# A decoder trunk on one core: zeros ahead of the first products, one product for the bias rows, and a new order around the second scan

## The chip, the cores and the metric

One core of a Trainium2 chip runs the whole kernel. The metric is device time in microseconds, the median of several runs. TensorE multiplies, VectorE and ScalarE move and combine, GpSimd does a few elementwise steps, SyncE (SP) issues all DMAs.

## The reference

One layer of a decoder trunk, sequence 256, width 1024. Four head groups of width 256 work side by side on one projected stream: S5 (a diagonal complex state space model), mLSTM (matrix memory), RWKV-7, and attention with a relative bias (one block at this length). Their normed outputs are concatenated and projected; then come cross-attention into 256 memory tokens and a SwiGLU feed-forward of 2816.

```python
x = x + rms(mix(rms(x)))        # S5 | mLSTM | RWKV-7 | MoBA, then the output projection
x = x + rms(xattn(rms(x), mem)) # keys and values from mem, 256 tokens, 4 heads
x = x + rms(swiglu(rms(x)))     # d_ff 2816
# S5: x_t = a x_(t-1) + B u_t (complex, diagonal); MoBA: softmax(q k + bias[bucket(i-j)]) v
```

## The kernel before

All weights are float32 and are split on the chip into a rounded part ("high", by ScalarE, L370) and a remainder ("rest", by VectorE or GpSimd, L376), so that a product is three passes (`mm3`, L397). Weights arrive in slots of 1 MB, numbered n, in a ring of two places at first; each slot is two halves, numbered i = 2n and 2n + 1. SP refills a place when both rests of its earlier slot are done (L1038).

Each engine runs an order written out by hand; `pe_open`, `wait_full` and `moved` tie a PSUM bank's filling to its eviction, and `free_of` names the semaphore that an eviction raises. So everything depends on where a step stands in its engine's list.

*Start.* TensorE first makes the relative bias: for each head h one product of a broadcast column of `rel` (33 rows) with a one-hot table (33 x 384) into bank 4 + h, the same row on all 128 partitions (L645). ScalarE copies them to E (L1230), SP stores E to `rel_scratch` in DRAM behind slot 5 (L1041), and behind slot 9 loads it back skewed, one column further on each partition, as the bias tile Bz (L1045). Then rw_wag and half of rw_k are projected (L648), and x's sum of squares follows (L650); ScalarE takes its root, and VectorE scales the projections with it (L1672).

*RWKV.* From kk, k, v and the decays, VectorE makes KR, Bh and Kh (L1772). Eight products A0 to A7, one per chunk and head, go to banks 4 to 7 in turn (L707); L0 and L1 go to banks 4 and 5 (L716), `rw_bkt` to bank 3. VectorE evicts the eight A with a mask (L1795). Then come mb_q and levels 1 to 5 of an inversion by doubling: level_p (L524), level_x (L537), masks by GpSimd (L1106), evictions by ScalarE and updates by VectorE (L1812).

*S5.* In four quarters q: s5_in on TensorE (L506), evicted by ScalarE; GpSimd rotates (L1080); VectorE scans (L1784); GpSimd rotates back (L1096); s5_out on TensorE (L514).

*Memory.* After mb_v, the last projection of x, h_split is filled with the normed memory's high part (ScalarE, L1339) and rest (VectorE, `mem_rest`, L1851, first tiles 0 to 3, then 4 to 7), on which the semaphore h_rest counts 3 and 4. wkv0 is the first product on it; its first half (half 24) needs tiles 0 to 3, its second (half 25) tiles 4 to 7 (L500).

*mLSTM's row maxima.* `m_row0` and `m_row1` spread a row of 4 heads over 128 partitions by a product with `head_sel`, 4 rows deep (L755), ahead of mb_v; VectorE adds them to E (L1872), ScalarE takes the exponent, and ml_weight (L1888) evicts the qk products with it. s5_in(6) and s5_in(7) go to the banks of qk2 and qk3.

*Order of VectorE there* (L1872 to L1908): the eight bias steps, rest 24, mem_rest 0 to 3, level_update(3), scan(1), mem_rest 4 to 7, rest 25, ml_weight 0 and 1, rest 26, mem_keys(0), level_update(4), rest 27, scan(2), ml_weight 2 and 3, and so on. GpSimd's order is at L1116.

*End of the S5 path.* VectorE makes z5y, three gelu steps to s5_arg, mem_keys(3) and rest 32 (L1984 to L1996). Half 32 is the first of values_low (L829).

Of the kernel before, what the change touches and what calls it, by code (L numbers as in the profile page):

```python
# [86 lines left out]
def trunk_kernel(nc, x_t, x_rows, mem_t, consts_d, params_d, weights_d, gains_d, rel_scratch, out):  # L87
    ctx = ExitStack()
    with ctx:
# [45 lines left out]
        def prm(name, rows=P):  # L135
            a, b = PARAM[name]
            return par[0:rows, a:b]
# [103 lines left out]
        def cols(n):  # L241
# [19 lines left out]
            rw_bonus rw_ysq s5_z gn_done xn_ready x_prob first_in xres_in gain_in rel_stored  # L261
# [131 lines left out]
        def _(pe):  # L393
# [34 lines left out]
            def split_values(n, name, b, act, parts=(0, 1)):  # L428

                o = v3((pe_open(pe, name, b) if 0 in parts else bank[b])[:, :], 256)  # L430
                for j in parts:
                    i = 2 * n + j
                    wait_rest(pe, i)
                    for m in range(2):
                        for k in range(4):
                            kt = 4 * j + k
                            last = mm3(o[:, m, :], [x[:, kt, m * P:(m + 1) * P] for x in act],
                                       [x[:, k, :] for x in split_half(i)], m + kt == 0, kt == KD - 1)
                    used(last, i, name if j else None)
# [202 lines left out]

            pe.wait_ge(S["first_in"], 16)
            pe.wait_ge(S["onehot_in"], 16)
            for h in range(NH):  # L645
                o = pe_open(pe, f"rel{h}", 4 + h)
                mm(o[:, 0:384], prm("rel", 33)[:, h:h + 1].to_broadcast([33, P]), const("onehot", 33)).then_inc(full[4 + h], 1)
# [59 lines left out]
            for c in range(NC):  # L707
                for h in range(NH):
                    i = c * NH + h
                    r, j = at(h)  # L710
                    b = 4 + i % 4
                    o = v4(pe_open(pe, f"A{i}", b)[:, :], 2, P)
                    kr = KR[r, :, j, c * P:(c + 1) * P]
                    mm(o[:, 0], Bh[r, j, c * P:(c + 1) * P], kr)
                    mm(o[:, 1], Kh[r, j, c * P:(c + 1) * P], kr).then_inc(full[b], 1)
# [9 lines left out]
            o = v4(pe_open(pe, "rw_bkt", 3)[:, :], 2, P)  # L725
# [3 lines left out]
            last.then_inc(full[3], 1)  # L729
# [25 lines left out]
            for m in range(2):  # L755
                b = 1 + m
                o = v3(pe_open(pe, f"m_row{m}", b)[:, :], T)
                for e in range(2):
                    h = 2 * m + e
                    last = mm(o[:, e, :], const("head_sel", NH)[:, h * P:(h + 1) * P], rows[2][0:NH, :])  # L760
                last.then_inc(full[b], 1)
            split_values(11, "mb_v", 0, h_split)
# [241 lines left out]
        def _(sp):  # L1004
# [7 lines left out]
            for n in range(1, NSLOTS):  # L1012
# [28 lines left out]
                if n == 5:  # L1041
                    for h in range(NH):
                        moved(sp, f"rel{h}")
                    sp.dma_start(rel_scratch.ap(), E_).then_inc(S["rel_stored"], 16)
                if n == 9:  # L1045
                    sp.wait_ge(S["rel_stored"], 16)
                    sp.wait_ge(S["rw_tilde"], 4)
                    skew = bass.AP(rel_scratch, P - 1, [[NH * 384 - 1, P], [384, NH], [1, T]])
                    sp.dma_start(Bz, skew).then_inc(S["rel_in"], 16)
# [8 lines left out]
        def _(pool):  # L1058
# [37 lines left out]
            def rotate_back(q):  # L1096

                cq, sq = cos[:, 2 * q:2 * q + 2, :], sin[:, 2 * q:2 * q + 2, :]
                pool.wait_ge(S["scanned"], q + 1)
                if q > 0:  # L1100
                    pool.wait_ge(S["s5_out_used"], q)
                for x, (a_, b_) in enumerate(((cq, t1), (sq, t2), (cq, t2), (sq, t1))):
                    last = g.tensor_tensor(pr[:, x], a_, b_, ALU.mult)  # L1103
                last.then_inc(S["rotated_back"], 1)
# [20 lines left out]
            rotate_back(1)  # L1125
            rotate(2)
            level_mask(5)
# [10 lines left out]
        def _(act):  # L1138
# [91 lines left out]
            for h in range(NH):  # L1230
                o = wait_full(act, f"rel{h}")
                a.activation(E[:, h, :], o[:, 0:384], ACT.Copy).then_inc(free_of(f"rel{h}"), 1)
# [351 lines left out]
        def _(dve):  # L1584
# [287 lines left out]
            for m in range(2):  # L1872
# [6 lines left out]
                last.then_inc(free_of(f"m_row{m}"), 1)  # L1879
            rests(H_WKV + 1)  # L1880
# [3 lines left out]
            scan(1)  # L1884
# [10 lines left out]
            rests(H_WKV + 2)  # L1895
# [99 lines left out]
            mem_keys(3)  # L1995
            rests(H_WKV + 9)  # L1996
# [342 lines left out]
```

## Time and profile before

| | us |
|---|---|
| median of 3 runs | 497.18 (497.12 to 499.23) |
| profiled execution | 499.94 |
| its span, first to last instruction | 498.2 |
| TensorE, VectorE, ScalarE, GpSimd busy | 479.7, 380.2, 258.8, 165.1 |

A profile is of one execution. Engine columns say how long an engine had an instruction under way, not how fast it was; TensorE's pace is read from the number of products in a stretch. In a timeline, the bracket behind a row says how long the engine was idle before it, and what released it.

### The profile page before, as it was taken

Reading aid. Unit: us, or ns where it says so; the run is one execution under the profiler, and the core shown is the slowest. Engines: PE = TensorE matmul, PEld = TensorE weight load, DVE = VectorE, ACT = ScalarE, POOL = GpSimd, SP = SyncE. Lnnn points to the kernel's source line nnn. Section 1 sums busy time; section 2 is a strip of 40 time slices with the busy share of each in tenths; the row PEclk is TensorE's granted clock in tenths of the full one; section 3 lists DMA queues with packets and bytes.
Section 4 is the critical chain, followed back from the end, with each engine's and each line's share of the span. In section 5 each row is a group of like instructions: output and inputs, shape, how many; then the busy total and the mean of one; then the engine's idle time right before and its main releaser. Section 6 shows DMA issues by size and latency. Waiting matters only on the chain.

```text
span 498.2 us, 8805 instructions
## 1 busy us (share of the span) xinstructions
PE 479.7 (96%) x3630; PEld 429.2 (86%) x3630; DVE 380.2 (76%) x466; ACT 258.8 (52%) x423; POOL 165.1 (33%) x99
## 2 busy tenths in 40 slices
PE   5999999999799999999999999999999999999995
PEld 3999898988689677888998887999999999988884
DVE  3799999888769868789544846899999999962134
ACT  5778884417133235668737746544444444443332
POOL 0004427793975520000000000434443334443450
PEclk9999999989799999999999999999999999999999
DMA  7885229220222223255653352265545555445502
GB/s 266 331 305 206 97 86 338 86 86 3 84 87 86 86 84 131 124 180 220 234 170 127 121 217 80 91 239 178 204 181 178 190 199 197 170 168 197 220 7 85
DMA packets 12693, 78.95 MB, mean 158 GB/s; under 512 B 1484, under 2 KB 2157, under 8 KB 4077
## 3 DMA queue, kind: packets, MB, share of 16 engines
q1 hardware_dynamic: 12652, 78.38, 43.7%
q8 instruction: 29, 0.48, 0.4%
q14 instruction: 12, 0.09, 0.1%
HBM read 76.54 MB, written 1.84 MB: 157 GB/s over the span
## 4 chain that ended last, share of the span: by engine, by line
PE 75%; DVE 16%; ACT 4%; issue 3%; DMA 1%; DVEq 0%; SPq 0%; ACTq 0%
PE bank L395 74%; DVE we_rest L376 3%; DMA kx<-x_t 1%; DVE h_rest L1854 1%; DVE arena L1667 1%; ACT we_high L370 1%; DVE arena L1797 1%; DVE bank L1614 1%; DVE wm_rest L376 1%; ACT arena L1376 1%; DVE arena L1922 1%; DVE wk_rest L376 1%; DVE arena L1684 0%; DVE arena L1992 0%; DVE arena L1779 0%
## 5 line engine op out<-in xcount | busy, mean ns | idle before, releaser
L376 POOL TENSOR_TENSOR w_rest<-ring,w_high 128x1024 fp32r<-128x1024 f32 x20 | 48.6, 2429 | 197.5 <-ACT w_high L370 197.5
L370 ACT ACTIVATE w_high<-ring 128x1024 fp32r<-128x1024 f32 x63 | 66.3, 1060 | 83.5 <-PE bank L395 83.5
L395 PE MATMUL bank<-h_high,w_high 128*128 128x256 f32 x368 | 99.8, 283 | 0.0
L395 PE MATMUL bank<-h_rest,w_high 128*128 128x256 f32 x344 | 97.3, 283 | 0.0
L395 PE MATMUL bank<-h_high,w_rest 128*128 128x256 f32 x320 | 90.6, 283 | 0.0
L376 DVE TENSOR_TENSOR w_rest<-ring,w_high 128x1024 fp32r<-128x1024 f32 x38 | 48.5, 1284 | 28.8 <-ACT w_high L370 28.8
L395 PEld LDWEIGHTS bank<-h_high,w_high 128*128 128x128 f32 x368 | 69.1, 192 | 0.5 <-issue 0.4
L395 PEld LDWEIGHTS bank<-h_rest,w_high 128*128 128x128 f32 x344 | 66.0, 192 | 0.0
L395 PEld LDWEIGHTS bank<-h_high,w_rest 128*128 128x128 f32 x320 | 61.4, 192 | 0.0
L395 PE MATMUL bank<-arena 64*64 64x64 f32 (+7 forms) x768 | 45.4, 247 | 1.6 <-DVE arena L1797 0.9
L395 PEld LDWEIGHTS bank<-arena 64*64 64x64 f32 (+4 forms) x768 | 37.2, 140 | 10.5 <-issue 4.7
L370 ACT ACTIVATE w_high<-third_slot 128x1024 fp32r<-128x1024 f32 x30 | 31.3, 1055 | 27.9 <-PE bank L395 27.8
L395 PE MATMUL bank<-h_high,we_high 128*128 128x256 f32 x128 | 38.3, 299 | 3.0 <-DVE we_rest L376 2.4
L1591 DVE RECIPROCAL fft<-fft 128x512 f32<-128x512 f32 (+1 forms) x12 | 37.0, 3086 | 0.4
L395 PE MATMUL bank<-h_rest,we_high 128*128 128x256 f32 x128 | 37.2, 291 | 0.0
L395 PE MATMUL bank<-h_high,we_rest 128*128 128x256 f32 x128 | 37.1, 290 | 0.0
L376 DVE TENSOR_TENSOR w_rest<-third_slot,w_high 128x1024 fp32r<-128x1024 f32 x20 | 24.6, 1243 | 16.3 <-ACT w_high L370 16.3
L376 POOL TENSOR_TENSOR w_rest<-third_slot,w_high 128x1024 fp32r<-128x1024 f32 x10 | 24.1, 2408 | 32.1 <-ACT w_high L370 32.1
L395 PE MATMUL bank<-w_high,act_high 128*128 128x512 f32 x80 | 31.2, 390 | 0.0
L395 PE MATMUL bank<-w_rest,act_high 128*128 128x512 f32 x80 | 31.1, 389 | 0.0
L395 PE MATMUL bank<-w_high,act_rest 128*128 128x512 f32 x80 | 31.1, 389 | 0.0
L1103 POOL TENSOR_TENSOR arena<-arena 128x512 f32<-128x512 f32 x16 | 24.5, 1558 | 18.0 <-DVE arena L1790 9.9
(347 smaller groups left out, 1223.9 us busy)
## 6 DMA issues: line engine op xcount, KB each, us to landing
ring<-weights SPq DMA_DIRECT2D x49, 1024.0 KB, 4.9
third_slot<-weights SPq DMA_DIRECT2D x15, 1024.0 KB, 4.8
gain<-gains SPq DMA_DIRECT2D x3, 512.0 KB, 5.8
cst<-consts SPq DMA_DIRECT2D x1, 1216.0 KB, 7.3
par<-params SPq DMA_DIRECT2D x1, 1168.0 KB, 11.0
kx<-x_t SPq DMA_DIRECT2D x2, 512.0 KB, 6.1
ring<-weights SPq DMA_DIRECT2D x2, 512.0 KB, 7.0
vx<-mem_t SPq DMA_DIRECT2D x1, 1024.0 KB, 10.4
```

The source lines that it names most:

```text
L370: nc.scalar.activation(split_half(i)[0], raw_half(i), ACT.Copy).then_inc(S["w_high"], 1)
L376: e.tensor_tensor(rest_, raw_half(i), high.bitcast(F32), ALU.subtract).then_inc(rest_done(i)[0], 1)
L395: return nc.tensor.matmul(out_, lhsT, rhs, start=start, stop=stop, skip_group_check=True)
L1103: last = g.tensor_tensor(pr[:, x], a_, b_, ALU.mult)
L1376: e = a.activation(Sm[:, h, lo:hi], Sm[:, h, lo:hi], ACT.Exp, bias=nmax[:, 4 * m + h:4 * m + h + 1], accum_out=mb_sum[:, 4 * m + h:4 * m + ...
L1591: return v.reciprocal(x, x)
L1614: v.tensor_tensor(o, o, copies(rstd_x[0:rows_], n), ALU.mult).then_inc(S["x_scaled"], 1)
L1667: last = v.scalar_tensor_tensor(cv[:, i, d:T], o[:, c, 0:T - d], cw[:, i, 3 - d:4 - d], cv[:, i, d:T], ALU.mult, ALU.add)
L1797: v.tensor_tensor(v3(A[:, i, :], 256), v3(o[:, :], 256), copies(mask2, 2), ALU.mult).then_inc(free_of(f"A{i}"), 1)
L1854: e = v.scalar_tensor_tensor(h_split[1][:, k, :], mem_h[:, k, :], prm("norm_mem")[:, k:k + 1], h_split[0][:, k, :].bitcast(F32), ALU.mult, ...
L1922: v.reciprocal(den, den).then_inc(S["ml_den"], 1)
```

## The change

- *Start:* TensorE waits for a tile of zeros (S0, filled by GpSimd's first memset), does four products of zeros into bank 0, then one rel product for all four heads (4 rows of output), then five products of zeros. ScalarE copies the four rows. SP stores 6 KB into an added last row of `rel_scratch` behind slot 5, copies that row within DRAM over the 128 others behind slot 7, and the skewed load behind slot 9 waits for this copy.
- *Banks:* A4 to A7 go to banks 0, 2, 3, 6 and `rw_bkt` to bank 7.
- *m_row:* its four products stand inside mb_v's first half, one after every second `mm3` tile of k.
- *VectorE:* scan(1) stands ahead of rest 24, rest 25 ahead of mem_rest 4 to 7.
- *ScalarE:* half 25 stands between the memory's tiles 3 and 4.
- *GpSimd:* rotate_back(1) waits for all of the memory's rest; level_mask(5) stands ahead of rotate(2).
- *S5's end:* rest 32 stands ahead of the gelu steps, mem_keys(3) between them.

```diff
-            def split_values(n, name, b, act, parts=(0, 1)):
+            def split_values(n, name, b, act, parts=(0, 1), between=None):
...
+                            if between and j == 0 and k % 2 == 1:
+                                between(2 * m + k // 2)
+            def keep_busy(n):
+                for i in range(n):
+                    mm(bank[0][:, 0:256], S0_[:, 0:P], S0_)
+            pe.wait_ge(S["zeros_ready"], 1)
+            keep_busy(4)
             pe.wait_ge(S["first_in"], 16)
             pe.wait_ge(S["onehot_in"], 16)
-            for h in range(NH):
-                o = pe_open(pe, f"rel{h}", 4 + h)
-                mm(o[:, 0:384], prm("rel", 33)[:, h:h + 1].to_broadcast([33, P]), const("onehot", 33)).then_inc(full[4 + h], 1)
+            o = pe_open(pe, "rel", 4)
+            mm(o[0:NH, 0:384], prm("rel", 33), const("onehot", 33)).then_inc(full[4], 1)
+            keep_busy(5)
...
-                    b = 4 + i % 4
+                    b = (4, 5, 6, 7, 0, 2, 3, 6)[i]
...
-            o = v4(pe_open(pe, "rw_bkt", 3)[:, :], 2, P)
+            o = v4(pe_open(pe, "rw_bkt", 7)[:, :], 2, P)
...
-            split_values(11, "mb_v", 0, h_split)
+            split_values(11, "mb_v", 0, h_split, between=max_row)
... SP
-                    sp.dma_start(rel_scratch.ap(), E_).then_inc(S["rel_stored"], 16)
+                    sp.dma_start(bass.AP(rel_scratch, P * NH * 384, [[384, NH], [1, 384]]),
+                                 E[0:NH, 0, :]).then_inc(S["rel_stored"], 16)
+                if n == 7:
+                    sp.wait_ge(S["rel_stored"], 16)
+                    sp.dma_start(bass.AP(rel_scratch, 0, [[NH * 384, P], [1, NH * 384]]),
+                                 bass.AP(rel_scratch, P * NH * 384, [[0, P], [1, NH * 384]])).then_inc(S["rel_copied"], 16)
                 if n == 9:
-                    sp.wait_ge(S["rel_stored"], 16)
+                    sp.wait_ge(S["rel_copied"], 16)
... GpSimd
                 pool.wait_ge(S["scanned"], q + 1)
+                if q == 1:
+                    pool.wait_ge(S["h_rest"], 4)
...
             rotate_back(1)
+            level_mask(5)
             rotate(2)
-            level_mask(5)
... ScalarE
             for k in range(KD):
+                if k == 4:
+                    highs(H_WKV + 2)
...
             project_values("mb_v", mbv)
-            highs(H_WKV + 2)
... VectorE
+            scan(1)
             rests(H_WKV + 1)
             for k in range(4):
                 mem_rest(k)
             level_update(3)
-            scan(1)
+            rests(H_WKV + 2)
             for k in range(4, KD):
                 mem_rest(k)
...
+            rests(H_WKV + 9)
             moved(dve, "s5_y")
             v.tensor_tensor(z5a, z5y, z5y, ALU.mult).then_inc(S["s5_step2"], 1)
+            mem_keys(3)
...
             v.tensor_tensor(z5a, z5a, z5y, ALU.mult).then_inc(S["s5_arg"], 1)
-            mem_keys(3)
-            rests(H_WKV + 9)
```

## Rows read from the trace of the kernel before

**Rows 1.** The page's chain that ended last: share of the span by engine.

```profile
PE 75%; DVE 16%; ACT 4%; issue 3%; DMA 1%; DVEq 0%; SPq 0%; ACTq 0%
```

**Rows 2.** The chain in order of time, start: start us, us, what.

```profile
10.94 11.91 PE bank L395 x78
```

**Rows 3.** Stretches: length, busy us (instructions) by engine, PEclk, DMA share, GB/s.

```profile
10.94:15.80 4.86, 4.86 (x22) 4.86 (x23) 4.13 (x7) 4.74 (x6) 0.00 (x0) 1.00 0.50 152
...
20.00:30.00 10.00, 10.00 (x85) 9.95 (x84) 8.28 (x17) 6.23 (x14) 0.00 (x0) 1.00 1.01 423
...
107.40:111.40 4.00, 4.00 (x22) 4.00 (x22) 3.15 (x9) 0.00 (x0) 3.92 (x3) 0.60 0.75 264
127.68:131.90 4.22, 4.22 (x19) 4.22 (x20) 2.17 (x3) 0.00 (x0) 4.14 (x3) 0.50 0.70 248
```

**Rows 4.** VectorE's timeline, 24 us: start, us, engine, line, operation; idle before.

```profile
24.05 0.70 DVE L1614 TENSOR_TENSOR bank<-bank,arena 128x512 f32<-128x512 f32 x1 [1.72 <-ACT arena L1177]
```

**Rows 5.** Timelines of VectorE and TensorE, 78 to 93 us.

```profile
78.32 4.86 DVE L1797 TENSOR_TENSOR arena<-bank,cst 128x512 f32<-128x512 f32 x8
...
82.13 0.69 PE L395 MATMUL bank<-arena 64*64 64x64 f32 x32 [0.16 <-DVE arena L1797]
...
91.97 0.42 DVE L1816 TENSOR_TENSOR arena<-arena,bank 128x256 f32<-128x256 f32 x1 [1.62 <-PE bank L395]
```

**Rows 6.** TensorE's timeline, the m_row products.

```profile
105.50 1.97 PE L395 MATMUL bank<-arena,cst 4*128 4x256 f32 x8
```

**Rows 7.** Timelines of TensorE, GpSimd and VectorE, 103 to 146 us.

```profile
117.68 0.39 PE L395 MATMUL bank<-h_high,wm_high 128*128 128x256 f32 x1
...
127.68 0.58 PE L395 MATMUL bank<-h_high,wk_high 128*128 128x256 f32 x1 [3.88 <-DVE wk_rest L376]
...
145.36 1.14 PE L395 MATMUL bank<-arena,par 32*128 32x256 f32 x8
...
103.63 5.38 POOL L1091 TENSOR_TENSOR arena<-arena 128x512 f32<-128x512 f32 x1
...
120.90 5.64 POOL L1103 TENSOR_TENSOR arena<-arena 128x512 f32<-128x512 f32 x4 [8.11 <-DVE arena L1790]
...
136.11 2.60 POOL L1113 TENSOR_TENSOR arena<-arena,cst 128x256 f32<-128x256 f32 x2
...
140.34 0.99 DVE L1892 SCALAR_TENSOR_TENSOR arena<-bank,arena 128x384 f32<-128x384 f32 x2
```

**Rows 8.** VectorE's timeline, 107 to 128 us.

```profile
107.96 0.48 DVE L1876 SCALAR_TENSOR_TENSOR arena<-bank,small,cst 128x256 f32<-128x256 f32 x1
...
113.22 1.23 DVE L376 TENSOR_TENSOR wm_rest<-ring,wm_high 128x1024 fp32r<-128x1024 f32 x1 [2.56 <-ACT wm_high L370]
115.47 1.68 DVE L1854 SCALAR_TENSOR_TENSOR h_rest<-vx,par,h_high 128x256 fp32r<-128x256 f32 x4 [1.03 <-ACT h_high L1340]
...
118.39 0.68 DVE L1789 TENSOR_TENSOR_SCAN arena<-small,arena 128x256 f32<-128x256 f32 x1
...
120.74 4.68 DVE L1854 SCALAR_TENSOR_TENSOR h_rest<-vx,par,h_high 128x256 fp32r<-128x256 f32 x4
125.34 2.28 DVE L376 TENSOR_TENSOR wk_rest<-ring,wk_high 128x1024 fp32r<-128x1024 f32 x1
```

**Rows 9.** Timelines of VectorE and TensorE, 176 to 181 us.

```profile
176.18 2.00 DVE L1992 TENSOR_SCALAR arena<-arena 128x512 f32<-128x512 f32 x1
...
180.78 0.47 PE L395 MATMUL bank<-wm_high,h_high 128*128 128x512 f32 x1 [0.83 <-DVE wm_rest L376]
```

**Rows 10.** Timeline of the start: the zeros on GpSimd, rel on TensorE.

```profile
0.71 0.31 POOL L1060 MEMSET arena<- 128x256 f32 x1 [0.29 <-POOLq L2331]
...
3.09 5.46 PE L395 MATMUL bank<-cst,par 33*128 33x384 f32 x8 [3.09 <-DMA cst<-consts]
```

**Rows 11.** DMA issues by line: count, KB each, median us to landing.

```profile
rel_scratch<-arena SPq DMA_DIRECT2D x1, 768.0 KB, 8.1
```

**Rows 12.** Groups of instructions, 100 to 180 us: busy us, mean ns of one.

```profile
L1093 POOL TENSOR_TENSOR arena<-arena 128x512 f32<-128x512 f32 x3 | 3.8, 1278 | 0.2
```

More of the change, by code:

```diff
@@ L260, in trunk_kernel @@
             sq_ready sq_m_ready rw_low rw_lowrank rw_kx_sq rw_cur rw_tilde ml_rows mem_col ml_em
-            rw_bonus rw_ysq s5_z gn_done xn_ready x_prob first_in xres_in gain_in rel_stored
+            rw_bonus rw_ysq s5_z gn_done xn_ready x_prob first_in xres_in gain_in rel_stored rel_copied
             rel_in x_new out_stored zeros_ready s5_co s5_c rotating scanned sincos mem_in
@@ L728, in _ @@
                     last = nc.tensor.transpose(o[:, e, j, :], src[:, j, 0:P], const("ident"))
-            last.then_inc(full[3], 1)
+            last.then_inc(full[7], 1)
             split_channel_major(9, "mb_q", 1, h_split)
@@ L754, in _, with max_row @@
             pe.wait_ge(S["ml_rows"], 2)
[L755 to L761, printed above, removed]
-            split_values(11, "mb_v", 0, h_split)
+            def max_row(h):
+                m, e = h // 2, h % 2
+                if e == 0:
+                    pe_open(pe, f"m_row{m}", 1 + m)
+                last = mm(v3(bank[1 + m][:, :], T)[:, e, :], const("head_sel", NH)[:, h * P:(h + 1) * P], rows[2][0:NH, :])
+                if e == 1:
+                    last.then_inc(full[1 + m], 1)
+            split_values(11, "mb_v", 0, h_split, between=max_row)
             level_x(3, 0)
@@ L1041, in _ @@
                 if n == 5:
-                    for h in range(NH):
-                        moved(sp, f"rel{h}")
-                    sp.dma_start(rel_scratch.ap(), E_).then_inc(S["rel_stored"], 16)
+                    moved(sp, "rel")
+                    sp.dma_start(bass.AP(rel_scratch, P * NH * 384, [[384, NH], [1, 384]]),
[4 more added lines that the diff above has]
+                                 bass.AP(rel_scratch, P * NH * 384, [[0, P], [1, NH * 384]])).then_inc(S["rel_copied"], 16)
                 if n == 9:
-                    sp.wait_ge(S["rel_stored"], 16)
+                    sp.wait_ge(S["rel_copied"], 16)
                     sp.wait_ge(S["rw_tilde"], 4)
@@ L1229, in _ @@
             a.activation(step, prm("log_step"), ACT.Exp).then_inc(S["s5_step"], 1)
-            for h in range(NH):
-                o = wait_full(act, f"rel{h}")
-                a.activation(E[:, h, :], o[:, 0:384], ACT.Copy).then_inc(free_of(f"rel{h}"), 1)
+            o = wait_full(act, "rel")
+            a.activation(E[0:NH, 0, :], o[0:NH, 0:384], ACT.Copy).then_inc(free_of("rel"), 1)
             highs(6)
@@ L1893, in ml_weight @@
                                        ALU.mult).then_inc(free_of(f"qk{h}"), 1)
-            rests(H_WKV + 2)
             ml_weight(0)
@@ L2332 @@
     aps = {name: nc.dram_tensor(name, v.shape, F32, kind="ExternalInput").ap() for name, v in arrays.items()}
-    rel_scratch = nc.dram_tensor("rel_scratch", (P, NH * 384), F32)
+    rel_scratch = nc.dram_tensor("rel_scratch", (P + 1, NH * 384), F32)
     out = nc.dram_tensor("out", (1, T, D), F32, kind="ExternalOutput").ap()
```

## The prediction

> **What bounds the kernel now.** I read the engines of the chain that ended last first: TensorE holds 75% of it, VectorE 16% [rows 1]. After 181 us the chain hardly leaves TensorE, so an order of work can win only where it does before: the start, 76 to 105 us, and 105 to 181 us. In the timelines I then looked, in each of these, for what TensorE or VectorE waited on.
>
> *Start.* The chain runs through 78 products from 10.94 to 22.85 us [rows 2] into x's sum of squares. See the pace: 22 products in 4.86 us at first, 85 in 10 us later [rows 3], 0.21 against 0.118 us each. That is the lower of the clock's two levels (1.2 GHz) against the upper (2.4 GHz); the granted clock column still says 1.00 there, so the pace is the evidence. VectorE meanwhile is idle for 1.72 us, from 22.33 to 24.05, until ScalarE has the root of that sum [rows 4]; from there it has few gaps up to 83 us.
>
> *76 to 105.* VectorE evicts the eight A products in 4.86 us from 78.32, and the L products start only at 82.13, after A5's eviction frees bank 5 [rows 5].
>
> *105 to 181.* The m_row products (8 passes, 4 rows deep, 1.97 us) [rows 6] are followed, with TensorE busy all the time, by a stretch at granted clock 0.60 [rows 3]. Then TensorE waits 3.88 us for the second half of wkv0 [rows 7]: the four later mem_rest take 4.68 us on VectorE beside GpSimd's rotate_back(1), where the first four took 1.68 beside an idle GpSimd, and the half's own rest takes 2.28 instead of 1.23 [rows 8]. After that wait products run at clock 0.50, 19 in 4.22 us [rows 3]. Last, TensorE waits 0.83 us at 180.78 [rows 9].
>
> **The change part by part.** Times are those of the profiled execution before. Each part is reckoned as if nothing earlier had moved, and the gains are added.
>
> *Zeros and one rel product at the start.* The zeros are there at 1.02 us [rows 10]. rel took 5.46 us for eight passes of 384 columns [rows 10], at most 0.68 us a pass, so a pass of zeros (256 columns) costs at most 0.46. Eight passes run from about 1.1 to 4.8, rel's two to 6.1, ten more to 10.7 at the latest. The first weight product comes at 10.94, so at the lower level they just fit, and at the upper they end sooner. If the clock is up at 10.94 and stays, the 23 products that ran at 0.21 save 23 x 0.093 = 2.1 us on TensorE. VectorE can take only 1.7 of it, since its own rests end at 22.33 [rows 4]. The wait for the first weights hides the zeros; without that cover each us over is a us lost. No row shows a product of zeros, so the gain is bounded by 0 (clock not lifted) and 1.7. I take **1.7**: the dense products from 10.94 on were followed by the rise near 15.8, and these are dense, unlike rel's 33 rows. ScalarE loses three of four rel copies, beside a wait for weights: 0.
>
> *rel rows through DRAM.* The 768 KB store that took 8.1 us [rows 11] becomes 6 KB behind slot 5 and a copy inside DRAM behind slot 7. SP's new waits are for things long done: rel_stored is issued two weight slots earlier, and the skewed load waits for rw_tilde anyway, two slots after the copy. Behind SP's waits stand only weight slots 7 to 9; slot 7 is issued ahead of the copy. From 0 to 8.1 us, if slot 7 came later by the whole old store and nothing covered it; I take **0**, because ScalarE and VectorE at that time work on slots that landed before, and because the old store itself stood between slots 5 and 6 and shows in no wait of the chain.
>
> *Banks of A.* A4 to A6 go to the free banks 0, 2, 3; A7 needs A2's eviction, L A0's and A1's, rw_bkt A3's. So the chain leaves VectorE after the third eviction, not the sixth: 3 x 0.61 = 1.8 us sooner [rows 5], less A7's four passes of 128 columns, 0.12 each by m_row's 1.97/8 for 256 [rows 6]: **1.3**. VectorE can follow: level_update(1) has 1.62 us of idle before it [rows 5]. Bounds 0.5 to 1.6.
>
> *Max rows among mb_v.* The same 8 passes in four pieces in mb_v's first half. mb_v starts 1.9 us sooner, but m_row1 is full only after 24 products and all 8 passes, near 111.0. If the clock stays up, 16 of mb_v's products save 0.093 each, 1.5 us. But VectorE is late now: m_row1's four bias steps, 0.48 or less each [rows 8], end near 112.4; then scan(1), 2.35 us, to 114.7, rest 24 to 115.9, mem_rest 0 to 3 to 117.5 [rows 8]. TensorE is through mb_v and level_x(3) by 116.6, waits 0.9 us and starts wkv0 at 117.5; before, 117.68 [rows 7]. The clock's gain is given back: **0.2**. If the clock falls all the same, m_row1 and all behind it come 1.0 us later.
>
> *scan(1) first, rest 25 ahead of mem_rest 4 to 7, rotate_back(1) behind them.* VectorE from 117.5: level_update(3) 1.3, rest 25 1.2, mem_rest 4 to 7 uncontended 1.68 [rows 8]: 121.7. ScalarE's parts come earlier. Before, 6.1 us of work lay between wkv0's first half, 117.68, and the wait [rows 7], so TensorE reaches the second half at 123.6 and doesn't wait: 127.68 - 123.6 = 4.1 us, and at the upper clock its 24 products take 2.9 us and not 5.0. Together 6.1 us.
>
> What is late next is GpSimd. rotate_back(1) starts at 121.75, 0.85 us later than before, because it now waits for all of the memory's split; queued behind it on GpSimd are level_mask(5) and rotate(2), and behind those scan(2) and ml_weight(2) on VectorE, whose eviction frees bank 2 for s5_in(6). Before, rotate_back(1) took 5.64, rotate(2) lasted to 136.1, 9.5, the mask 2.60 [rows 7]. After: 121.75 + 5.64 + mask 1.2 (my guess where VectorE leaves it alone) to 2.6 + rotate(2) six by 1.28 [rows 12] to 9.5 = 136.3 to 139.5, then scan(2) 2.35 and ml_weight 0.5 [rows 7]: 139.2 to 142.3. TensorE had 12.7 us of work between wkv0's end, 127.68 + 5.0, and s5_in(6), 145.36 [rows 7], so it is there near 126.5 + 12.7 = 139.2. The gain at that point is 3.1 to 6.1; I take rotate(2) slowed as before (level_update(4) and a rest stand beside it again) and the mask not: s5_in(6) at 140.9, with the 0.2 above **4.3** in round terms. VectorE's scan(2) then ends at the same 140.3 as before [rows 7], but the idle it had ahead of level_update(5) shrinks, so its long row from there to 180 moves with TensorE.
>
> *The last edit.* Rest 32 goes ahead of the three gelu steps (one of 2.00 us beside GpSimd) and so ends near 176.5, not just ahead of 180.78: TensorE's 0.83 us go [rows 9]. s5_arg comes later by rest 32 and mem_keys(3), 1.8, and earlier by what the 2.00 us step loses once GpSimd is through: about even. **0.8**; bounds 0 to 0.8.
>
> **Sum:** 1.7 + 0 + 1.3 + 4.3 + 0.8 = 8.1 us. The profiled execution took 499.94 (span 498.2): 491.8. The median shown is 497.18, 2.8 lower; I carry the gain over: **489.1**. Part of that 2.8 may be low clock that the change removes, so the median may gain less.
>
> **The rivals.**
> - *The clock isn't held at the start.* For: zeros, and up to 3 us without work behind them until 10.94. Against: the passes are dense. 489.1 + 1.7 = 490.8.
> - *GpSimd becomes the bound at s5_in(6).* rotate(2) and the mask both slowed, gain 3.1: 490.3; with one operation held as in the last rival, up to 494.4.
> - *The clock falls anyway around mb_v or wkv0.* For: 116.6 to 117.5 is a new wait. m_row1 later by 1.0, and 16 slow products of wkv0, 1.5: 490.1 to 491.6. The rows show the fall right behind m_row, with no idle [rows 3, 6]. The Trainium skill (TensorE: Matmul & The Clock Gate, HAM oscillation) puts a fall down to idle gaps between bursts of products; by that rule spreading m_row cures nothing and the new wait is the risk, which is this rival's upper end. The fall near 108 us speaks against that rule, the one beside the 3.88 us wait agrees with it.
> - *VectorE locks GpSimd out (slower).* One product on GpSimd took 5.38 us [rows 7], 4.1 above the 1.28 of its like [rows 12], while VectorE worked without a break. The 12 operations of rotate_back(1), mask and rotate(2) are now what TensorE waits for. Each one so held costs 4.1: two eat the gain (497.3), from the third on the kernel is slower (501.4).
>
> **How the numbers follow.** Forecast 0.50; first rival 0.17; second 0.15; third 0.09; two held operations 0.05; three 0.04. The likeliest is the forecast: 489.1. Down: the full 6.1 at s5_in(6), 1.8 more, and scatter of 1 us: 486.2. Up: 0 at the start, 3.1 in the middle and the clock falling: 493.4. The 8.1 of the DRAM copy stays outside, at under 0.05. Beyond 0.5% (2.5 us, about what a measurement of this kernel can tell): faster 0.91, within 0.05, slower 0.04.
>
> **What would show it.** Right: products at 0.12 us from 10.94; VectorE's first scaling of rw_wag near 22.4; no wait ahead of wkv0's second half; a wait of 1 to 3 us at s5_in(6) put down to VectorE's ml_weight; no wait at values_low. Wrong: products at 0.21 us at 11 us; granted clock below 1 between 100 and 140; GpSimd operations above 2.5 us in rotate(2); a wait of over 1.5 us ahead of wkv0's first half; a wait of ScalarE for slot 7.

## The result and the profile after

The changed kernel takes 496.52 us (median of 20 runs, 493.55 to 497.34); the kernel before, run beside it, takes 499.07 (20 runs, 497.12 to 500.11). The ratio is 0.9946, 95% interval 0.9935 to 0.9957: 2.6 us faster where 8.1 were forecast, and above the top of the range, 493.4. The profiled execution took 495.62 us (span 493.8) against 499.94 (498.2): 4.3 us less.

The chain that ended last, share of the span by engine, as [rows 1]:

```profile
PE 76%; DVE 13%; issue 3%; POOL 3%; ACT 3%; DMA 1%; SPq 0%; DVEq 0%; ACTq 0%; POOLq 0%
```

VectorE's share fell from 16 to 13%; GpSimd (POOL) is new with 3%.

*Start.* TensorE's and VectorE's timelines, as [rows 4, 10] (start us, us, engine, line, operation; in brackets the idle time before and what ended it):

```profile
1.08 3.78 PE L395 MATMUL bank<-arena 128*128 128x256 f32 x8 [1.08 <-POOL arena L1076]
4.79 1.00 PE L395 MATMUL bank<-cst,par 33*4 33x384 f32 x2
5.72 2.43 PE L395 MATMUL bank<-arena 128*128 128x256 f32 x10
10.54 0.39 PE L395 MATMUL bank<-h_high,we_high 128*128 128x256 f32 x1 [2.39 <-DVE we_rest L376]
...
22.90 0.70 DVE L1632 TENSOR_TENSOR bank<-bank,arena 128x512 f32<-128x512 f32 x1 [0.96 <-ACT arena L1195]
```

Two stretches behind the wait, with the granted clock third from the end, as [rows 3]:

```profile
10.50:12.00 1.50, 1.46 (x12) 1.46 (x13) 1.50 (x5) 1.50 (x3) 0.00 (x0) 1.00 0.91 376
12.00:15.30 3.30, 3.30 (x19) 3.30 (x18) 2.55 (x4) 3.15 (x4) 0.00 (x0) 0.51 0.28 71
```

The first eight passes of zeros take 0.47 us each, the last ten 0.24: the zeros do lift the clock, by 5.7 us. Then TensorE waits 2.39 us for the first weights, runs some twelve products at 0.12 us each, and at 12 us the clock is down to 0.51 for 3.3 us. VectorE's first scaling is 1.15 us earlier, and it still waits 0.96.

*Middle.* TensorE's timeline, as [rows 6, 7]:

```profile
104.44 0.36 PE L395 MATMUL bank<-wm_high,h_high 128*128 128x256 f32 x1 [0.33 <-DVE wm_rest L376]
105.31 0.69 PE L395 MATMUL bank<-arena,cst 4*128 4x256 f32 x2
...
109.91 0.69 PE L395 MATMUL bank<-arena,cst 4*128 4x256 f32 x2
...
113.61 2.93 PE L395 MATMUL bank<-arena 64*64 64x64 f32 x68
117.23 0.36 PE L395 MATMUL bank<-h_high,wm_high 128*128 128x256 f32 x1 [0.69 <-DVE h_rest L1872]
...
123.26 0.39 PE L395 MATMUL bank<-h_high,wk_high 128*128 128x256 f32 x1
...
140.09 1.59 PE L395 MATMUL bank<-arena,par 32*128 32x256 f32 x8 [1.96 <-DVE arena L1911]
141.62 5.09 PE L395 MATMUL bank<-arena 64*64 64x64 f32 x80
146.48 2.58 PE L395 MATMUL bank<-arena,cst 128*64 128x256 f32 x20
```

The four pairs of max-row passes (two of them shown) stand in mb_v; the wait ahead of wkv0's second half, 3.88 us in [rows 7], is gone (123.26, no bracket). In its place stands a wait of 1.96 us at s5_in(6), for ml_weight (L1911). The row behind it, 80 small products, took 3.58 us before (146.43 in the rows of before below); it takes 5.09 now. The stretches say why:

```profile
136.00:140.00 4.00, 2.13 (x18) 1.93 (x17) 2.85 (x6) 1.47 (x2) 1.45 (x2) 1.00 0.00 0
140.00:144.00 4.00, 3.91 (x54) 3.48 (x56) 2.86 (x5) 1.08 (x2) 4.00 (x3) 0.72 0.01 4
144.00:147.00 3.00, 3.00 (x46) 2.65 (x44) 2.18 (x4) 0.00 (x0) 2.83 (x3) 0.80 0.00 0
```

GpSimd and VectorE behind that wait, as [rows 7, 8]:

```profile
121.26 5.00 POOL L1121 TENSOR_TENSOR arena<-arena 128x512 f32<-128x512 f32 x4 [9.78 <-issue]
...
135.83 1.29 POOL L1110 TENSOR_TENSOR arena<-arena 128x512 f32<-128x512 f32 x1
...
110.65 0.48 DVE L1894 SCALAR_TENSOR_TENSOR arena<-bank,small,cst 128x256 f32<-128x256 f32 x1 [1.57 <-PE bank L395]
119.46 1.67 DVE L1872 SCALAR_TENSOR_TENSOR h_rest<-vx,par,h_high 128x256 fp32r<-128x256 f32 x4
137.15 0.69 DVE L1807 TENSOR_TENSOR_SCAN arena<-small,arena 128x256 f32<-128x256 f32 x1 [6.39 <-POOL arena L1110]
139.51 1.00 DVE L1911 SCALAR_TENSOR_TENSOR arena<-bank,arena 128x384 f32<-128x384 f32 x2
```

The last four mem_rest take 1.67 us, not 4.68. rotate_back(1) starts at 121.26, rotate(2) ends at 137.1; scan(2), and ml_weight behind it, wait 6.39 us for that.

The gain, read at five points. Before's times that have no group are TensorE's rows of `rw_bkt`, the mLSTM numerator and the fold behind the S5 output, shown here from the kernel before, with the row ahead of the numerator:

```profile
82.76 0.66 PE L728 MATMUL bank<-cst,arena 128*128 128x128 f32 x4
...
146.43 3.58 PE L395 MATMUL bank<-arena 64*64 64x64 f32 x80
149.79 2.58 PE L395 MATMUL bank<-arena,cst 128*64 128x256 f32 x20
...
191.34 1.53 PE L608 MATMUL bank<-cst,arena 128*128 128x128 f32 x12
```

and the first and the last of them after:

```profile
80.81 0.66 PE L737 MATMUL bank<-cst,arena 128*128 128x128 f32 x4
...
186.95 1.53 PE L610 MATMUL bank<-cst,arena 128*128 128x128 f32 x12
```

| up to | before | after | sum so far | this part | forecast |
|---|---|---|---|---|---|
| first scaling (start) | 24.05 | 22.90 | 1.15 | 1.15 | 1.7 |
| rw_bkt (banks) | 82.76 | 80.81 | 1.95 | 0.80 | 1.3 |
| s5_in(6) (middle) | 145.36 | 140.09 | 5.27 | 3.32 | 4.3 |
| numerator (behind it) | 149.79 | 146.48 | 3.31 | -1.96 | not priced |
| fold behind the S5 output (end) | 191.34 | 186.95 | 4.39 | 1.08 | 0.8 |

Of the 1.96 us lost behind s5_in(6), 1.5 are that row of small products, and 0.46 stand in s5_in's own row (1.53 us to the next row's start instead of 1.07); the latter are there with the clock held too (E2, E16).

### The profile page after: what moved, and what is told of

Same layout as the page of the kernel before. It is cut to its first block, busy times and chain, and to the rows that moved or that the text cites. A ratio compares the mean times of both kernels' runs of the same rounds, so it can differ in the third digit from the quotient of the medians.

```text
span 493.8 us, 8823 instructions
## 1 busy us (share of the span) xinstructions
PE 480.1 (97%) x3642; PEld 428.7 (87%) x3642; DVE 376.1 (76%) x466; ACT 257.9 (52%) x420; POOL 164.6 (33%) x99
## 4 chain that ended last, share of the span: by engine, by line
PE 76%; DVE 13%; issue 3%; POOL 3%; ACT 3%; DMA 1%; SPq 0%; DVEq 0%; ACTq 0%; POOLq 0%
PE bank L395 74%; DVE we_rest L376 3%; POOL arena L1121 1%; DMA kx<-x_t 1%; DVE arena L1685 1%; ACT we_high L370 1%; DVE bank L1632 1%; DVE wk_rest L376 1%; DVE arena L1808 0%; DVE wm_rest L376 0%; POOL arena L1104 0%; DVE arena L1702 0%; DVE arena L1694 0%; DVE arena L1807 0%; ACT arena L1273 0%
## 5 line engine op out<-in xcount | busy, mean ns | idle before, releaser
L395 PE MATMUL bank<-arena 64*64 64x64 f32 (+8 forms) x786 | 52.8, 260 | 1.7 <-POOL arena L1076 1.1
L395 PEld LDWEIGHTS bank<-arena 64*64 64x64 f32 (+4 forms) x786 | 42.8, 149 | 12.1 <-issue 4.1
```

Of the source, the lines that this page charges most:

```text
L395: return nc.tensor.matmul(out_, lhsT, rhs, start=start, stop=stop, skip_group_check=True)
```

## The experiments

All are compared with the kernel before, run beside them (499.05 to 499.6 in these series). Runs of one kernel differ by up to 4 us, the quicker ones mostly, but not always, with the higher mean granted clock; where they fall into groups the text says so. E14 to E16 ran on another chip than E1 to E13, so across these two sets it is the ratios that compare. E7, E12, E13, E14 and E16 take parts of the change on the kernel before, the others are edits of the changed kernel; there is no E8.

**E1: ml_weight ahead of scan(2).**

```diff
-            scan(2)
             ml_weight(2)
             ml_weight(3)
+            scan(2)
```

> The changed kernel with ml_weight(2) and (3) ahead of scan(2) on VectorE, nothing else. Theory A (the new bound is GpSimd: TensorE waits 1.96 us at s5_in(6) for ml_weight(2), which stands behind scan(2), which waits for rotate(2); the stretch at low clock behind that wait costs 1.5 us more): no wait at s5_in(6), granted clock 1.00 from 138 to 147 us, level_x(5) paced as at 126 us; against the changed kernel's 496.5 median 2.5 to 3.5 us less, about 493.5. Theory B (the loss lies earlier, in mb_v with its max rows and in the start; the wait at s5_in(6) is only slack of VectorE seen from TensorE): the wait moves to level_update(5) or to the den chain, and the time stays within 0.7 us of 496.5.

493.04 us, ratio 0.9882 (0.9863 to 0.9901). s5_in(6) starts at 137.61 without a wait, and the row behind it takes 3.58 us again:

```profile
137.61 1.14 PE L395 MATMUL bank<-arena,par 32*128 32x256 f32 x8
138.68 3.58 PE L395 MATMUL bank<-arena 64*64 64x64 f32 x80
```

This execution's start was 0.4 us better by chance too (first scaling at 22.51). So s5_in(6) waited for GpSimd only through the order on VectorE: ml_weight needs nothing of scan(2).

**E2: the wait filled with zeros.**

```diff
             wkv(1, 1)
+            for i in range(4):
+                mm(bank[5][:, 0:256], S0_[:, 0:P], S0_)
             s5_in(6, 2)
```

> The changed kernel with four products of zeros (8 passes, about 1.7 us at the upper clock) between wkv1 and s5_in(6), into a bank that is free there; the wait itself stays. Theory A1 (the wait lets the clock fall, and that costs 1.5 us on level_x(5) and num): granted clock 1.00 from 140 to 147 us and about 1.5 us less than 496.5, 495.0. Theory A2 (the clock falls for the small products there, wait or not): clock below 1 there as before, time within 0.5 us of 496.5, or later by what the zeros overrun the wait.

494.29 us, ratio 0.9909 (0.9888 to 0.9931). Zeros from 137.30, s5_in(6) at 139.45, the row behind it 3.58 us, granted clock 1.00 throughout. In this trace the wait stays and the clock's fall is gone. The runs fall into two groups: three at 493.30 to 493.74 (mean granted clock 0.999 or 1.00) and three at 494.85 to 495.56 (0.994). The trace is of the first; its first scaling came at 22.29, 0.6 us ahead of the changed kernel's trace. What the second group loses no trace shows.

**E3: max rows in one block again.**

```diff
-            split_values(11, "mb_v", 0, h_split, between=max_row)
+            for h in range(NH):
+                max_row(h)
+            split_values(11, "mb_v", 0, h_split)
```

> The four max row products stand in one block ahead of mb_v again; the rest is the changed kernel (496.52). Theory A (what is lost in the middle is lost at s5_in(6), and the spreading of the max rows keeps the clock up but costs TensorE itself 1.1 us in switches between 4 rows and 128): the block takes 2.0 us, m_row1 is full about 2 us earlier, VectorE and GpSimd behind it come 0.5 to 1.5 us earlier and so does s5_in(6); the clock falls behind the block as in the kernel before (0.6 over 4 us, some 16 products at 0.21 us), which TensorE pays before wkv0 where it has to wait anyway: 495.5 to 496.5. Theory C (the spreading is the loss, the clock doesn't fall without it either, since VectorE's order is now another): wkv0 1.2 us earlier and so is all behind it: 495.0 to 495.5. Theory D (the spreading earns what it was meant to earn): the clock falls and wkv0's first half comes at 117.9 or later instead of 117.2: 497 to 498.

494.79 us, ratio 0.9915 (0.9898 to 0.9932), under all three ranges of the expectation. In its trace block and mb_v run from 104.52 to 113.85, 9.3 us, with the clock at 0.68 around 108; spread, in the changed kernel, from 104.44 to 113.61, 9.2 us, with the clock at 1.00. So in these traces spreading buys the clock (1.5 us, 9.33 less the 7.84 of the block in E12, where the clock stayed up) and pays nearly as much in switches (1.3, 9.17 less 7.84); and as a block m_row1 is there sooner: VectorE's fifth bias step, the first on m_row1, starts at 108.53 and not at 110.65, though this execution's start was 0.6 us later. In this trace that hardly moves s5_in(6) (139.88 against 140.09), since scan(1) then waits for GpSimd's rotate(1) and takes longer beside it; the 1.7 us between the medians are more than the two traces show.

**E4: no zeros.**

```diff
-            keep_busy(4)
...
-            keep_busy(5)
```

> The changed kernel without the nine products of zeros; rel stays one product. Theory A (the zeros save only the products between 10.5 us and the fall of the clock, 0.8 us, because the 2.4 us gap behind them lets it fall again): 23 slow products at the start as in the kernel before, first scaling of rw_wag 0.7 to 0.9 us later, time 0.5 to 0.9 us above 496.5. Theory B (the zeros do nothing in most runs, since the fall comes at once): within 0.3 us of 496.5.

497.49 us, ratio 0.9969 (0.9957 to 0.9981). First product at 10.80, 22 products in the 4.7 us from there, first scaling at 24.35 behind 2.18 us of idle. The zeros earn about 1 us of the change's time.

**E5: rotate_back(1) without the added wait.**

```diff
-                if q == 1:
-                    pool.wait_ge(S["h_rest"], 4)
```

> rotate_back(1) on GpSimd doesn't wait for the memory's rest; the rest is the changed kernel (496.52). Theory A (the wait keeps VectorE's mem_rest 4 to 7 alone, and what makes s5_in(6) late is that ml_weight stands behind scan(2) on VectorE): rotate_back(1) starts near 116, beside mem_rest 4 to 7, which take 4 to 5 us again instead of 1.7, and wkv0's second half waits 2 to 4 us; GpSimd is through rotate(2) 2 to 4 us earlier, so that no wait is left at s5_in(6), whose start moves by little: 496 to 498. Theory B (the wait only makes GpSimd late; the new places of scan(1) and rest 25 suffice): wkv0's second half still has its operands, s5_in(6) 2 us earlier, and the clock behind it doesn't fall: 493 to 494.5.

497.61 us, ratio 0.9972 (0.9959 to 0.9985). VectorE's timeline, and TensorE's, of an execution 1.5 us above that median (499.12):

```profile
115.36 5.71 DVE L1870 SCALAR_TENSOR_TENSOR h_rest<-vx,par,h_high 128x256 fp32r<-128x256 f32 x4
121.21 0.55 PE L395 MATMUL bank<-h_high,wm_high 128*128 128x256 f32 x1 [4.75 <-DVE h_rest L1870]
```

Beside rotate_back(1) the first four mem_rest took 5.71 us, not 1.67, and wkv0 waited 4.75 us, with its products at 0.21 us behind. I had expected the contention at the later four and the wait at the second half. scan(2) then comes at 140.36, later than with the added wait (137.15): GpSimd gains nothing by starting earlier.

**E6: nine products of zeros behind rel.**

```diff
-            keep_busy(5)
+            keep_busy(9)
```

> The changed kernel with nine instead of five products of zeros behind rel, so that the gap to the first weight product shrinks from 2.4 to under 1 us. Theory A (the gap lets the clock fall at 12 us): 0.12 us a product from 10.5 us on, VectorE's first scaling of rw_wag at about 22.0, time 0.7 to 1.0 us below 496.5. Theory B (products of zeros don't count towards the clock, it rose at 5 us by rel or by chance): slow products at 12 us as before, time as before or, where the zeros run past 10.5, longer by that.

494.94 us, ratio 0.9925 (0.9902 to 0.9948). The 18 passes end 0.5 us ahead of the first weights, the products run at 0.12 us from 10.46 on, and VectorE's first scaling comes at 22.17 with no wait. The gain, 1.6 us, is more than the 0.7 to 1.0 expected; in this trace the clock also stayed up behind the wait at s5_in(6), so not all of it need be the start's.

**E7: the start alone, on the kernel before.**

```diff
+            keep_busy(4)
...
-            for h in range(NH):
-                o = pe_open(pe, f"rel{h}", 4 + h)
+            o = pe_open(pe, "rel", 4)
...
+            keep_busy(5)
```

> The kernel before (499.1) with the start of the change alone: zeros, one product for the bias rows, their copy in DRAM. Theory A (the zeros lift the clock, but the idle time behind them lets it fall again after some products, so that the start gives 0.7 to 1.2 us of the 1.7 that was reckoned; the copy in DRAM costs nothing): VectorE's first scaling at 22.9 to 23.4 instead of 24.05, 498.0 to 498.5, with the middle as before: 1.97 us of max rows, 3.9 us of waiting at wkv0's second half. Theory B (the start gives all of 1.7, and the rest of the change is what fell short): 497.3 to 497.5. Theory C (the copy in DRAM or its waits on SP hold up weight slots): ScalarE waits for slot 7 or 8, and the time is 499 or more.

498.17 us, ratio 0.9983 (0.9971 to 0.9995): 1.3 us. In its trace the clock rose later, so the zeros took longer and left no gap, and it held:

```profile
6.16 4.27 PE L395 MATMUL bank<-arena 128*128 128x256 f32 x10
10.70 0.39 PE L395 MATMUL bank<-h_high,we_high 128*128 128x256 f32 x1 [0.27 <-DVE we_rest L376]
...
22.19 0.69 DVE L1624 TENSOR_TENSOR bank<-bank,arena 128x512 f32<-128x512 f32 x1
```

That execution gained 1.86 at the first scaling, all that was there. Behind the copy in DRAM, issued at 44.7, ScalarE waits for no slot of weights up to 60 us: the copy costs nothing.

**E9: E1 and E6 together.**

```diff
-            scan(2)
             ml_weight(2)
             ml_weight(3)
+            scan(2)
...
-            keep_busy(5)
+            keep_busy(9)
```

> Two edits of the changed kernel together: ml_weight(2) and (3) ahead of scan(2) on VectorE (alone 493.04) and nine products of zeros behind the bias rows instead of five (alone 494.94). Theory A (each takes away one low clock stretch or wait, at different places, and the first one's runs already had the clock up at the start in part): no wait at s5_in(6), products at 0.12 us from 10.5 on, 491.5 to 492.8, with little scatter. Rival (the long zeros' gain of 1.6 us came from the place behind s5_in(6), where that run's clock stayed up by luck): no more than the first alone, 493.0.

492.97 us, ratio 0.9872 (0.9854 to 0.989), 492.27 to 493.19: no more than E1 alone, as the rival had it. E1's traced execution had the clock up at the start already; whether its other runs did no trace shows. The middle's gain now stops at the end of the S5 path:

```profile
173.97 0.50 PE L395 MATMUL bank<-wm_high,h_high 128*128 128x512 f32 x1 [1.20 <-DVE kx L1881]
```

TensorE waits for mem_keys(3), which stands behind the gelu's square, 2.38 us beside GpSimd.

**E10: E9 and the block of E3.** Edits as shown there.

> Three edits of the changed kernel together: ml_weight(2) and (3) ahead of scan(2), nine products of zeros behind the bias rows, and the max rows as one block ahead of mb_v. The first two alone gave 492.97 with no wait of TensorE from wkv0 to 158 us. Theory A (the spreading is a loss of TensorE's own time, 1.1 us by the two traces, and the clock falls behind the block for about 16 products): the block gives back 1.1 and the fall costs 1.5, of which TensorE's wait of 0.7 us ahead of wkv0 takes up some: 492.6 to 493.4. Rival (the block is better outright, as its 494.79 against 496.52 says): 491.3 to 492.2. Second rival (with the wait at s5_in(6) gone, nothing pays for the fall): 493.5 to 494.2.

492.65 us, ratio 0.9863 (0.9843 to 0.9882). Here the first eight of the 18 passes ran at the lower level (6.16 to 9.73), the last ten at the upper, and they ended at 11.8, later than the weights; the wait at wkv0 is 0.25, and the clock was at 0.81 and 0.76 from 144 to 152 with TensorE busy throughout.

**E11: E10 and mem_keys(3) ahead of the square.**

```diff
             rests(H_WKV + 9)
+            mem_keys(3)
             moved(dve, "s5_y")
             v.tensor_tensor(z5a, z5y, z5y, ALU.mult).then_inc(S["s5_step2"], 1)
-            mem_keys(3)
```

> As the run before it, and mem_keys(3) ahead of the gelu's square on VectorE. In the run with two edits TensorE waited 1.2 us at values_low for that mem_keys, since the square took 2.38 us beside GpSimd. Theory A (what TensorE waits for there is only the place of mem_keys(3)): no wait at values_low, 0.8 to 1.2 us less than the run before it: 491.4 to 492.6. Rival (s5_arg comes later by mem_keys(3), 0.7 us, and ScalarE's part of the S5 path behind it sets the end): the wait moves on to the S5 output, no gain: 492.6 to 493.4.

490.89 us, ratio 0.9836 (0.9818 to 0.9855), 490.6 to 492.23; span 488.8. No wait at values_low is left. Its traced execution (490.60) still has the fall behind the block, to 0.50 over 2 us. The lowest of all: 8.7 us under the median of before in that series, and 5.6 under the change's.

**E12: the change without its middle.** The start of E7, and:

```diff
-                    b = 4 + i % 4
+                    b = (4, 5, 6, 7, 0, 2, 3, 6)[i]
...
+            rests(H_WKV + 9)
             moved(dve, "s5_y")
...
-            mem_keys(3)
-            rests(H_WKV + 9)
             solve_rhs(1)
```

> The change without its middle: zeros, one product for the bias rows, the banks of A, and rest 32 ahead of the gelu; max rows, scan(1), the memory's split and GpSimd's order as in the kernel before. The start alone gave 498.17. By the prediction's own terms 1.3 + 0.8 come on top: 496.0 to 496.3. Theory A (the banks give 0.8 and the end 0.8 to 1.1): 496.2 to 496.8, so that the middle, which was to give 4.3, gave next to nothing in the median (496.52 with it). Rival (the parts don't add: without the middle VectorE has no room at the end or the start's gain is taken up by the 3.9 us of waiting at wkv0's second half): 497.5 to 498.5, and the middle gave 1 to 2.

496.17 us, ratio 0.9938 (0.9921 to 0.9956): the same as the whole change. Start, banks and end give 3.4 of the 3.8 that were forecast for them; on top of them the middle gives nothing in the median. The runs fall into two groups, three at 495.14 to 495.64 and three at 496.69 to 496.91; the trace is of the first. TensorE's timeline:

```profile
103.43 1.97 PE L395 MATMUL bank<-arena,cst 4*128 4x256 f32 x8
...
111.27 2.93 PE L395 MATMUL bank<-arena 64*64 64x64 f32 x68
...
124.14 0.39 PE L395 MATMUL bank<-h_high,wk_high 128*128 128x256 f32 x1 [3.88 <-DVE wk_rest L376]
```

Two stretches of it:

```profile
108.00:112.00 4.00, 4.00 (x52) 3.87 (x53) 2.13 (x5) 1.68 (x3) 4.00 (x4) 1.00 0.28 115
124.00:128.00 4.00, 3.86 (x20) 3.86 (x21) 2.31 (x4) 0.00 (x0) 3.92 (x3) 0.60 0.62 233
```

Behind the same block of max rows the clock stayed at 1.00 here, and block and mb_v took 7.84 us: 1.3 less than spread. So the fall at 108 in [rows 3] need not come. It is rarely absent, though: behind a block the clock went down to 0.50 over 2 us in five of the six traces (before, E3, E7, E10, E11), in E12's alone not, and in none of the eleven traces with the max rows spread. The wait of 3.88 us is there as before, and the clock falls behind it.

**E13: the middle alone, on the kernel before.** The diff's hunks for max rows, GpSimd, ScalarE and VectorE up to `rests(H_WKV + 2)`, and nothing else.

> The middle alone on the kernel before (499.1): max rows among mb_v, scan(1) first, rest 25 ahead of mem_rest 4 to 7, rotate_back(1) behind them, the mask ahead of rotate(2). The prediction's term is 4.3: 494.8. Theory A (3.3 at s5_in(6) of which the clock that falls behind the wait there takes 1.5 back): 497.2 to 498.0, with a wait of about 2 us at s5_in(6), and the wait at values_low longer than 0.8. Rival (nothing falls behind the wait, and the end lets it through): 495.5 to 496.5.

497.81 us, ratio 0.9952 (0.993 to 0.9974), in two groups: five runs at 494.86 to 495.10 (mean granted clock 0.998), seven at 497.80 to 498.86 (0.992 to 0.995). The quick group lies 4.6 us below the median of before in that series, with the 4.3 of the forecast, the other 0.7 to 1.8. (Before has quick runs of its own: two of the sixteen beside it took 497.20 and 497.66, and the quick group is only some 2.5 us below these.) The trace is of the slower one (shown with E16).

**E16: the middle alone, the wait filled.** E13 with the four products of E2.

> The middle alone, with four products of zeros in the wait at s5_in(6) and nothing else moved: s5_in(6) starts when it did. Theory A (the fall of the clock behind the wait is what parts the two groups, and activity in the wait holds it): one group at 494.8 to 495.5. Rival (the two groups come from elsewhere, the start or wkv0): two groups again, 3 us apart.

495.55 us, ratio 0.9937 (0.9915 to 0.9958), one group, 495.40 to 496.13, granted clock 0.999 in every run. TensorE's timeline in E13, then in E16:

```profile
140.51 2.47 PE L395 MATMUL bank<-arena,par 32*128 32x256 f32 x8 [1.96 <-DVE arena L1901]
142.91 5.82 PE L395 MATMUL bank<-arena 64*64 64x64 f32 x80
```

```profile
140.50 1.59 PE L395 MATMUL bank<-arena,par 32*128 32x256 f32 x8 [0.23 <-DVE arena L1903]
142.02 3.58 PE L395 MATMUL bank<-arena 64*64 64x64 f32 x80
```

The stretches of E13, then of E16:

```profile
140.00:144.00 4.00, 3.49 (x28) 2.62 (x30) 2.44 (x4) 1.19 (x2) 3.91 (x3) 0.63 0.00 0
144.00:148.00 4.00, 4.00 (x60) 3.52 (x58) 2.62 (x6) 0.00 (x0) 3.83 (x4) 0.51 0.02 4
```

```profile
140.00:144.00 4.00, 3.77 (x74) 3.04 (x72) 3.59 (x6) 1.08 (x2) 3.92 (x3) 1.00 0.00 0
144.00:148.00 4.00, 4.00 (x42) 3.13 (x39) 3.66 (x5) 0.00 (x0) 3.83 (x3) 1.00 0.01 4
```

s5_in(6) starts at the same time to 0.01 us; the spans differ by 3.1 us (496.8 and 493.7). This is the clean measurement of what the clock costs behind that wait when it falls. The small products behind it are the same in both, so it is the unfilled wait that lets the clock fall, in seven of E13's twelve runs if the slower group is that one.

**E14: the middle alone, ml_weight ahead of scan(2).** E13 with the edit of E1.

> The middle alone (before plus the middle: 497.81, in two groups of runs, five at 494.9 to 495.1 and seven at 497.8 to 498.9), with ml_weight(2) and (3) ahead of scan(2). Theory A (the two groups differ by whether the clock falls behind the wait of 2 us at s5_in(6), which costs about 3 us; without the wait it doesn't fall there): one group, 493.0 to 494.5, the wait's 2 us below the quick group less what the end gives back at values_low. Rival (the clock falls there whether TensorE waits or not, behind s5_in's and the levels' small products): two groups again, near 493.3 and 496.

495.14 us, ratio 0.9939 (0.9915 to 0.9963), in two groups all the same: five runs at 494.53 to 495.16, three at 497.31 to 497.49. In the trace, of the second group, the clock is at 1.00 from 96 to 176 us; the loss stands at values_low, where rest 32 is still late. TensorE's timeline, and a stretch behind it:

```profile
176.78 0.77 PE L395 MATMUL bank<-wm_high,h_high 128*128 128x512 f32 x1 [2.36 <-DVE wm_rest L376]
```

```profile
178.00:180.00 2.00, 2.00 (x6) 1.52 (x6) 0.10 (x1) 0.00 (x0) 0.00 (x0) 0.50 0.47 74
```

The wait at s5_in(6) has moved to values_low, where it was 0.7 us in E13, and the clock falls behind it there. Neither theory had that. Whether this fall is what parts the two groups one trace can't say, and the mean granted clock speaks against it: it is 0.995 or 0.996 in all eight runs. That execution's start was also 0.9 us later than E13's (first scaling 24.06 against 23.12).

**E15: E11 with the max rows spread.** E9 with the edit of E11.

> As the run of 490.89, with the max rows spread among mb_v as in the change. Theory A (the spreading costs TensorE 1.1 us and holds the clock there): 491.0 to 492.0, with little scatter, against 490.6 to 492.2 as a block. Rival (the spreading is a plain loss): 492.0 to 493.

492.61 us, ratio 0.9868 (0.9841 to 0.9895), 491.02 to 493.34: nearer to the rival, in two groups, three runs at 491.02 to 491.98 and three at 493.23 to 493.34. As a block it was 490.89, on the other chip; the ranges overlap, so that the block is better is likely, with E3, and not settled by this pair alone.

## Why the prediction was wrong

The median's gain fell short of the forecast by 5.5 us, and the time by 7.4. 3.7 of the 7.4 are terms (8.1 less the table's 4.39); 1.9 is the base, since the three runs shown lay in the quicker part of the kernel's runs (497.18; with 20 runs 499.07); 1.8 is that the profiled execution of before lies 0.9 above its median and that of after 0.9 below.

- **The middle, 4.3, is the step that failed.** The wait of 1 to 3 us at s5_in(6) was forecast, with its place and releaser, and came as 1.96. The sum went on behind it as if the products there ran at the upper level; they don't: 1.5 us in the trace of after, 3.1 between E13 and E16. Alone and with the clock held the term comes near: 4.6 in E13's quick group, 3.5 in E16 (499.05 less 495.55). On top of the other parts it stays smaller: E2, with the wait filled, lies 1.9 us below E12 (1.4 by the ratios), and E1, without the wait, 3.1 (2.8). I had read in [rows 3] that products behind a wait run at 0.50, and used that for the wait that goes, not for the one that comes.
- *The adding up.* The gains were added as if each stood alone. Measured apart, the middle gives 1.8 (E13) and the rest 3.4 (E12), 5.2 together, and the change gives 2.6. The traces show one reason: in E12 the fall behind the block, which spreading is to take away, is absent already, worth 1.5 us (9.33 in E3 less 7.84). The cause of the rest stays open.
- *Also in the middle:* I took the falls near 108 and 128 in [rows 3] for properties of the kernel. E12's trace lacks the first behind the same products, though five of six traces with the block have it. A clock read in one execution is one draw.
- *The signs.* Those listed for the middle and the end all came, and none of the wrong ones there did: the list watched the clock up to 140 us, and it fell behind 140.
- *Max rows, 0.2.* Mechanism right, size off: the clock stayed up, as in all eleven traces with the rows spread, and eight passes in four pieces cost 3.3 us of TensorE (9.17 less mb_v's own 5.87, E12's 7.84 less 1.97) where 1.97 was reckoned. TensorE also waited 0.33 us for mb_v's own rest at 104.44, a wait that the block had covered. m_row1, scan(1) and GpSimd's chain came later for it than the moves ahead of them allowed.
- *scan(1), rest 25, mem_rest, rotate_back(1):* right. mem_rest 1.67 us, no wait at wkv0's second half, GpSimd not locked out in rotate(2) (five of its six operations at 1.3 us, one at 2.24). E5 shows that the added wait is what does it. The rival that ended slower had no ground here.
- *Start, 1.7.* It is 1.15 in this execution, where the clock fell again behind the gap of 2.39 us, 1.86 in E7's trace, where the gap was 0.27, 1.3 in E7's median. A gap need not bring the fall: behind 2.13 us in E1 and 2.12 in E12 the products stayed at 0.12. The rival "the clock isn't held" and the forecast are each right in some runs. Part of the 1.15 isn't the change's: with the old start the first scaling came at 23.12 in E13 and E16 and 24.06 in E14, as x's transfer landed (ScalarE's first step on x starts at 6.33, 6.35 and 6.93). It starts at 6.98 in the trace of before and at 6.57 in that of the change, 0.41 us of the 1.15.
- *Banks, 1.3.* 0.80: A7 and the L products took 1.69 us from A2's eviction on (79.12 to 80.81), where I had 0.5 and 0.63. A7's passes are of 256 columns (64x256 in its row), not 128 as I reckoned. Within the bounds.
- *DRAM copy, 0:* right. *End, 0.8:* 1.08, the wait gone as forecast. But its cover is thin: as soon as TensorE comes sooner, 1.2 us are back (E9), and one more move is wanted (E11).

The rival "the clock falls anyway" had the right mechanism at the wrong wait: the 0.69 us ahead of wkv0, where no fall came. The Trainium skill (TensorE: Matmul & The Clock Gate, HAM oscillation) puts falls down to idle gaps between bursts of products. E13 against E16 agrees: the filled gap held the clock, in six runs of six. Other rows do not: [rows 3] at 107.40, the other blocks of max rows, and E10 at 144 to 152 show it down with TensorE busy all the time. And not every gap brings a fall: in E6 the row behind the same 1.97 us of waiting took 3.58 us.

## What to carry over

When a move takes a wait away, find the wait that comes next and price the work behind it at the lower clock as well, since the fall can cost more than the wait. If that wait can't be removed, products of zeros in it are worth trying; if it can, as by putting the eviction that TensorE needs ahead of a step that itself waits for another engine, do that, and then look for the next one down the chain. Read the clock in several executions before a term rests on it, and take the base from as many runs as the result.

## What was not expected of the hardware

- Products of zeros lifted the clock and held it: a pass of 256 columns took 0.47 us in the first row of zeros and 0.24 in the second, where without zeros the first 22 products ran at 0.21 us (E4), and with the wait filled the mean granted clock was 0.999 in six runs of six (E16).
- When it rises at the start differs from execution to execution with the same code: during rel (4.8 to 5.8 us) in the changed kernel's trace, only at about 10.4 us in E7's. So a fixed number of zeros either leaves a gap (2.39 us) or runs over (E10: 18 passes of zeros ended at 11.8, with the weights there by 10.4 in E11; in E15 the first product came at 11.75). The Trainium skill (TensorE: Matmul & The Clock Gate, Part 1: The HAM clock gate) says that the number of slow products at a kernel's start varies from run to run; the traces agree.
- Two passes 4 rows deep between dense products cost 0.8 us (1.53 from one such pair to the next, less six products at 0.12), 0.49 in a block.
- Four operations of VectorE on the memory took 1.67 us alone and 5.71 beside GpSimd's (E5).
